# Matrix memory of a streaming encoder layer: the mask of four heads as one product of 512 columns, VectorE's sum and quotient one tile behind, the output gate's product on GpSimd

### Which function is being tuned?

```python
def _mlstm_block(q, k, v, ig, lf, c, n, m):
    b = jnp.cumsum(lf, axis=-1)
    causal = jnp.tril(jnp.ones((L, L), dtype=bool))
    dmat = jnp.where(causal, b[..., :, None] - b[..., None, :] + ig[..., None, :], -jnp.inf)
    ...
    s_inter = jnp.exp(inter - m_t)
    wqk = jnp.exp(dmat - m_t[..., None]) * jnp.einsum('bhtd,bhsd->bhts', q, k)
    num = s_inter[..., None] * jnp.einsum('bhtd,bhde->bhte', q, c) + jnp.einsum('bhts,bhse->bhte', wqk, v)
    den = s_inter * jnp.einsum('bhtd,bhd->bht', q, n) + jnp.sum(wqk, axis=-1)
    h = num / jnp.maximum(jnp.abs(den), jnp.exp(-m_t))[..., None]
    ...
    c_new = s_old[..., None, None] * c + jnp.einsum('bhs,bhsd,bhse->bhde', wg, k, v)
    n_new = s_old[..., None] * n + jnp.einsum('bhs,bhsd->bhd', wg, k)
    return h, (c_new, n_new, m_new)
...
hc = ((hc - mu) * lax.rsqrt(var + LN_EPS)).transpose(0, 2, 1, 3).reshape(B, L, ML_V_WIDTH)
yc = (hc * ml_norm_g.astype(F32)).astype(x.dtype) * jax.nn.sigmoid(ml_o)
```

### Which lines change?

TensorE writes the mask of four heads with one matmul of 512 columns (the mask broadcast along the heads), and then adds the four 4-row products to it. VectorE's order in the loop becomes: weigh tile i, add inter and intra of tile i-1, update the state with tile i, divide tile i-1. The multiplication with the output gate goes from VectorE to GpSimd.

```diff
+            pool.wait_ge(o_in, 16)
+            for i in range(NT):
+                pool.wait_ge(hat_ready, i + 1)
+                pool.tensor_tensor(hc[:, i, :], hc[:, i, :], m.o_gate[:, i, :], ALU.mult).then_inc(yc_ready, 1)
...
+                nc.tensor.matmul(g.bank[0][:], g.ident[:], mask[:].unsqueeze(1).broadcast_to([P, H, P]), start=True,
+                                 stop=False, skip_group_check=True)
                 for h in range(H):
-                    out = g.bank[0][:, h * P:(h + 1) * P]
-                    nc.tensor.matmul(out, g.sel[:, h, :], m.w[:, cols], start=True, stop=False)
-                    last = nc.tensor.matmul(out, g.ident[:], mask[:], start=False, stop=True)
+                    last = nc.tensor.matmul(g.bank[0][:, h * P:(h + 1) * P], g.sel[:, h, :], m.w[:, cols],
+                                            start=False, stop=(h == H - 1), skip_group_check=True)
...
-            for i in range(NT):
+            def weigh(i):
                 ...
-                if i < NT - 1:
-
-                    dve.wait_ge(c_prod, i + 1)
-                    if i:
-                        dve.wait_ge(c_ready, i)
-                    new_state(c_state, i, 6)
+            def add_inter(i):
                 ...
+            def divide(i):
                 ...
+            for i in range(NT):
+                weigh(i)
+                if i:
+                    add_inter(i - 1)
+                if i < NT - 1:
+
+                    dve.wait_ge(c_prod, i + 1)
+                    if i:
+                        dve.wait_ge(c_ready, i)
+                    new_state(c_state, i, 6)
+                if i:
+                    divide(i - 1)
+            add_inter(NT - 1)
+            divide(NT - 1)
...
-                link(last)
-                if i == 0:
-                    dve.wait_ge(o_in, 16)
-                nc.vector.tensor_tensor(hc[:, i, :], hc[:, i, :], m.o_gate[:, i, :], ALU.mult).then_inc(yc_ready, 1)
+                last.then_inc(hat_ready, 1)
```

More of the change, by code:

```diff
@@ L1714, in stage_mlstm @@
         std_ready = sem("r_std_ready")
+        hat_ready = sem("r_hat_ready")
         yc_ready = sem("r_yc_ready")
```

### What does the profiler show before the change?

The page is one execution under the profiler, slowest core; times in us unless marked ns, Lnnn a source line. Parts: engine busy times, 40 slices in busy tenths (PEclk is TensorE's granted clock), DMA queues, the critical chain, the costliest instruction groups (busy, mean ns, idle before and its releaser), DMA issues. The chain is left out here.

```text
span 2785.3 us, 40710 instructions
## 1 busy us (share of the span) xinstructions
PE 2556.0 (92%) x15168; PEld 2300.0 (83%) x15168; DVE 1580.5 (57%) x2533; ACT 1331.9 (48%) x2070; POOL 632.1 (23%) x494
## 2 busy tenths in 40 slices
PE   7999999998887899999989788799999999999990
PEld 7998887886566899999978467699999999999980
DVE  4656411227557445444444464677677777677774
ACT  4665411135322434334331321577777777777762
POOL 1000200024011011111114141333433433433433
PEclk9999999999998899999999889899999999999995
DMA  8221322230772665555542212788888888888864
GB/s 248 75 64 51 97 99 80 83 121 1 279 220 18 171 169 133 133 146 148 142 153 91 94 56 78 262 254 263 275 253 266 275 250 264 275 252 266 276 178 162
DMA packets 391376, 467.99 MB, mean 168 GB/s; under 512 B 21566, under 2 KB 314550, under 8 KB 391259
## 3 DMA queue, kind: packets, MB, share of 16 engines
q1 hardware_dynamic: 369160, 395.81, 46.4%
q0 software_dynamic: 17760, 60.34, 9.0%
q10 hardware_dynamic: 4338, 10.23, 1.0%
HBM read 397.62 MB, written 68.70 MB: 167 GB/s over the span
## 5 line engine op out<-in xcount | busy, mean ns | idle before, releaser
L3134 PE MATMUL banks<-slot_rowsT,expert_w_high 128*128 128x384 f32 x2048 | 604.0, 363 | 0.2 <-issue 0.2
L3136 PE MATMUL banks<-slot_rowsT,expert_w_low 128*128 128x192 f32 x2048 | 515.3, 252 | 0.0
L3136 PEld LDWEIGHTS banks<-slot_rowsT,expert_w_low 128*128 128x128 f32 x2048 | 392.8, 192 | 1.2
L3134 PEld LDWEIGHTS banks<-slot_rowsT,expert_w_high 128*128 128x128 f32 x2048 | 386.0, 188 | 2.0 <-issue 0.6
L3170 ACT CAST expert_w_high<-expert_w 128x2048 fp32r<-128x2048 f32 x128 | 238.2, 1909 | 20.6 <-DMA expert_w<-in_exp_w 20.6
L3229 DVE TENSOR_TENSOR expert_w_low<-expert_w,expert_w_high 128x2048 fp32r<-128x2048 f32 x96 | 216.8, 2284 | 21.4 <-ACT expert_w_high L3170 21.4
L3039 POOL TENSOR_TENSOR expert_w_low<-expert_w,expert_w_high 128x2048 fp32r<-128x2048 f32 x32 | 147.5, 4609 | 265.2 <-ACT expert_w_high L3170 265.2
L2082 PE MATMUL banks<-xT_chunk_high,w_gates_high 128*128 128x384 f32 x576 | 193.1, 335 | 14.6 <-DVE xT_chunk_low L2150 14.6
L2083 PE MATMUL banks<-xT_chunk_low,w_gates_high 128*128 128x384 f32 x576 | 193.0, 335 | 0.0
L2084 PE MATMUL banks<-xT_chunk_high,w_gates_low 128*128 128x384 f32 x576 | 192.9, 335 | 0.0
L3295 DVE TENSOR_TENSOR expert_w_low<-expert_w,expert_w_high 128x1024 fp32r<-128x1024 f32 x128 | 157.0, 1227 | 54.6 <-ACT expert_w_high L3199 54.6
(11 more groups left out here) (499 smaller groups left out, 6129.2 us busy)
## 6 DMA issues: line engine op xcount, KB each, us to landing
expert_w<-in_exp_w SPq DMA_DIRECT2D x128, 1024.0 KB, 8.9
expert_w<-in_exp_w SPq DMA_DIRECT2D x32, 2048.0 KB
w_gates<-in_w_in SPq DMA_DIRECT2D x72, 512.0 KB, 4.6
cached_k<-in_cache_sb_k SPq DMA_DIRECT2D x16, 1024.0 KB, 9.9
cached_v<-in_cache_sb_v SPq DMA_DIRECT2D x16, 1024.0 KB, 10.4
w_stream<-in_w_in SPq DMA_DIRECT2D x48, 256.0 KB, 4.0
w_proj<-in_w_pa SPq DMA_DIRECT2D x24, 512.0 KB, 5.1
w_stream<-in_w_in SPq DMA_DIRECT2D x16, 512.0 KB, 4.9
```

Of the source, the lines that this page charges most:

```text
L3134: nc.tensor.matmul(out[:, 0:2 * SLOTS], hi, xgT[:, par, k].rearrange("p a s -> p (a s)"), start=(k == 0), stop=(k == DT - 1), skip_group_c ...
L3136: last = nc.tensor.matmul(out[:, 0:SLOTS], lo, xgT[:, par, k, 0, :], start=False, stop=(k == DT - 1), skip_group_check=True)
```

### How fast was the old version?

| | before |
|---|---|
| time, median of 3 runs | 2781.17 us (2777.9 to 2792.32) |
| the profiled execution's own time | 2787.05 us |
| its span | 2785.3 us |
| mean granted TensorE clock | 0.958 |
| busy: TensorE / VectorE / ScalarE / GpSimd | 92% / 57% / 48% / 23% |

### What was expected?

The prediction took TensorE to bound the loop, with the stores of the requests' states ending the stage. Eight tiles gaining 1.15 us each gave 2781.2 - 9.2 = 2772 us, range 2766 to 2779; the output gate's move gained nothing.

### Did it help?

The kernel needs nearly the same time, 0.32% less.

| | before | after |
|---|---|---|
| median of 17 runs each | 2783.45 us | 2774.42 us |
| lowest to highest | 2777.9 to 2792.32 us | 2770.49 to 2783.63 us |
| ratio after / before | | 0.9968, 95% interval 0.9958 to 0.9979 |
| profiled execution: own time, span | 2787.05, 2785.3 us | 2778.34, 2776.6 us |
| mean granted TensorE clock | 0.958 | 0.959 |

The kernel is 0.32% faster, about 9 us by the medians; the interval spans 6 to 12 us. The median of before over 17 runs is 2.3 us above that of its first three (2781.17 us).

What follows compares the result with a forecast made beforehand.

Steps and rivals of the forecast that it cites:

- eight tiles of 1.15 us each: Loop of the stage: a tile falls from 6.90 to 5.75 us, so eight tiles gain 9.2 us.
- the starting point: Time of the kernel before from which the forecast subtracted its gain: 2781.2 us.
- one step, on the output gate: Stage's end: the gate's product on GpSimd shortens the last chain but gains nothing, since the stores end at 904.9 us.
- a cost of about 0.2 us in each product that follows one of another height: TensorE's exponents: paid eight times a tile in the old order, about twice in the new; 3.2 us becomes 2.0.
- TensorE's need at 5.65 us a tile: Loop: TensorE's work per tile after the change, with exponents at 2.0 instead of 3.2 us.
- VectorE's nearly equal, at 5.5: Loop: VectorE's work of 5.3 us a tile, about 5.5 with its small gaps, nearly equals TensorE's.
- 0.1 us a tile for the two engines' waits on each other: Loop: allowance for TensorE and VectorE waiting on each other, giving a tile of 5.75 us.
- The strongest way to the other side: Loop and stage's end: tile stays 6.9 us, GpSimd adds 0.5 us a tile, nine times; 2784 us.

### Why was the prediction right?

The prediction was 2772 us, 9.2 us less than before, as eight tiles of 1.15 us each; measured was 2774.4 us, 9 us less, and each tile gained 1.19 us (6.90 to 5.71). Of the 2.4 us between forecast and time 2.3 lie in the starting point: the median of before rose from 2781.2 us in 3 runs to 2783.5 in 17. The mechanism of the gain held; one step, on the output gate, was wrong and cost nothing, and one condition, VectorE's order, was missing from the reasoning though it was in the change.

The main cause is the turn between products of 4 rows and of 128 rows on TensorE. TensorE was busy for all of the loop, and of the 6.90 us of a tile 3.23 went to eight small products in alternation, one every 0.41 us, while four products of 128 rows took 0.90 us in all. I read from this a cost of about 0.2 us in each product that follows one of another height. Two runs show it. With the 4-row operands padded to 128 rows, and the order untouched, the same eight products started every 0.22 us and took 1.8 us instead of 3.23, which is 0.18 us for each turn. With the mask as four products of 128 columns one behind the other, instead of one of 512, the exponents took 2.07 us against 2.04: the long form is worth next to nothing, the grouping nearly everything.

By the Trainium skill, page "TensorE: Matmul & The Clock Gate", section "Why this matters for your kernels", a lone product of 32 rows takes the same time as one of 128. The trace with the mask as four products, whose small ones have 4 rows, agrees nearly: in groups of four of one height a product of 4 rows takes 0.27 us and one of 128 rows 0.25. In alternation either takes 0.41, so here the neighbours matter.

The prediction had TensorE's need at 5.65 us a tile and VectorE's nearly equal, at 5.5. That held: after the change TensorE is busy throughout at 5.71 us, and VectorE for 5.4 of them. But the prediction passed over that this needs VectorE's new order. With the mask's change alone a tile took 6.46 us: the weighing, the next scores, the intra part, the sum and the quotient formed a ring in which TensorE waited 0.71 us a tile. With VectorE's order alone it took 6.90 us, since TensorE was still the limit. So of the 1.19 us the mask brings 0.44 alone, the order brings nothing alone, and together they bring 0.75 more. Two small errors cancelled, which was luck: I allowed 0.1 us a tile for the two engines' waits on each other, and TensorE waited for nothing; and TensorE's own need came out 0.06 us above my 5.65, since the exponents take 2.04 us instead of 2.0 and my sum, redone, gives 5.67.

That the move of the output gate's product to GpSimd gains nothing was right in the outcome; the step that said it would shorten the last chain (normalisation, gate, turn and copy of nine tiles) was wrong. I took GpSimd's product as work beside VectorE's. The chain grew: from the first store of the requests' states to the last copy it took 21.0 us against 18.6 before, a tile every 1.98 us instead of 1.75. VectorE's normalisation and GpSimd's product hardly overlap, as two lines of the trace after say (the first with the duration in ns: shortest, median, longest; the second with start and duration in us):

```profile
L1999 DVE TENSOR_SCALAR hc<-hc,hc_mean_var,hc_rstd x36: 331/335/1323, 872.7 to 889.3; 128x128 f32<-128x128 f32 x36
...
877.97 1.28 DVE L1999 TENSOR_SCALAR hc<-hc,hc_mean_var,hc_rstd 128x128 f32<-128x128 f32 x1
```

Before, all 36 took 337 to 346 ns, and with the product alone put back on VectorE they take 336 to 346 again. Now some take up to 1.32 us. The one shown lasts from 877.97 to 879.25 us, beside a product of GpSimd from 877.87 to 879.17: VectorE waits it out. The page "SBUF — State Buffer" of the Trainium skill, section "Who interferes with whom", calls it an exclusive lock on ports that VectorE and GpSimd share, and the two durations agree.

The longer chain cost nothing that can be measured, because the stores of the requests' states end the stage at about the same time: they are through 19.5 to 21.6 us behind the first one. With the product back on VectorE the kernel stood at a ratio of 0.9966 to before, with the whole change at 0.9968, and the stage took 101.2 us in both; the intervals can't tell 1 us from nothing. In the trace of the whole change, which has the quickest stores of all (19.5 us), the queue then waited 1.4 us for GpSimd's chain, against 0.2 us for the other engines in every other trace. That the longer chain, 21.0 us, came out so near to the length of the stores was luck.

The strongest way to the other side had TensorE and VectorE locked at 6.9 us a tile, and GpSimd's product making the last chain 0.5 us a tile longer until it passes the stores by 3 us. The first half didn't come (5.71 us a tile); of the second came 0.23 us a tile, and 1.4 us in one trace.

The sums meet as follows. From the stage's start to the first store the kernel before, traced a second time, and the trace after differ by 9.46 us (88.81 and 79.35), eight times 1.18; the stage gains 10.2 us (111.4 and 101.2), of which some 0.7 lies in how long the ends took. The first pair of traces shows 11.4 us for the stage and only 8.7 us for the span. Two pieces of scatter lie in that: the first trace of before took 2.9 us longer up to the first store than its second, more than half of it in 3 us at half clock in its second tile; and the stages between the one that follows and the experts, which the change doesn't touch, took 318 to 324 us in the eight traces, in no order of kernels (before: 320.3 and 318.2; after: 324.2). What causes that scatter wasn't tried. The medians of 17 runs, 9 us, lie where the eight tiles put them.

### What carries over to other kernels?

Where TensorE alternates between products of few rows and of many, put those of one height together, or pad the small operand: the padded copy has the price of its zeros once (here about 0.8 us up to the first store), and the order can stay. Before one engine's part of a loop is cut, work out the ring of waits through the other engines too; here 0.75 of the 1.19 us a tile would have stayed in it. And work moved to GpSimd isn't free where VectorE runs beside it: look at whether VectorE's longest operation grows to the length of GpSimd's, as it did here from 0.35 to 1.32 us.

### What did the runs show of the hardware?

- Two neighbouring products of different height (4 and 128 rows) start every 0.41 us at full clock (granted clock 1.00, 2.4 GHz), products of equal height every 0.22 us, with the same number of columns (128).
- The same turn at half clock (granted clock 0.50, 1.2 GHz), in the first tile of the trace of before, makes a product start every 0.72 us; with equal heights, in the first tile of the kernel with the small operands padded, it is 0.43 us.
- VectorE's product of numerator and reciprocal, 128x512, in one tile of the trace after took 1.16 us instead of 0.69, when a product of GpSimd of 0.62 us began at the same moment (822.89 us).
- VectorE's normalisation of 128x128 took up to 1.32 us beside GpSimd's product of 1.30 us, and 0.34 us without it.
